# Decoder layer with 32 experts: down-weight layout, combine behind the gate/up matmuls, and load order

**Trace summary.** One profiled execution on the slowest core, in us unless ns is written; L12 is line 12 of the kernel. 1 busy time (PEld: TensorE's weight loads), 2 busy tenths in 40 slices (PEclk: granted clock), 3 DMA queues, 4 the chain that ended last, 5 costly groups with the idle time before them and its releaser, 6 DMA issues.

```text
span 1456.8 us, 22843 instructions
## 1 busy us (share of the span) xinstructions
PE 1315.7 (90%) x7958; PEld 631.6 (43%) x7958; DVE 442.2 (30%) x862; ACT 230.5 (16%) x537; POOL 230.5 (16%) x468
## 2 busy tenths in 40 slices
PE   7998788999889899999989999898999988899993
PEld 5787564776646233333333333322333333233331
DVE  1124543321452722232322322221222212222225
ACT  1125443121320210011010110100010100010102
POOL 2000000001011321122121121211121211121202
PEclk9999799999999899999999999999999999999997
DMA  9326247533488899999999999999999999999994
GB/s 293 119 91 209 84 151 283 177 116 116 149 290 349 345 376 419 421 420 421 421 421 401 387 422 420 421 421 421 393 393 421 421 420 421 421 373 412 422 420 183
DMA packets 101072, 483.17 MB, mean 332 GB/s; under 512 B 7978, under 2 KB 40930, under 8 KB 51618
## 3 DMA queue, kind: packets, MB, share of 16 engines
q1 hardware_dynamic: 98994, 475.30, 81.7%
q0 software_dynamic: 1952, 6.59, 1.3%
q10 hardware_dynamic: 48, 0.13, 0.0%
HBM read 476.35 MB, written 5.64 MB: 331 GB/s over the span
## 4 chain that ended last, share of the span: by engine, by line
PE 62%; SPq 16%; DMA 10%; DVE 5%; issue 4%; ACT 2%; POOL 0%; DVEq 0%; ACTq 0%; POOLq 0%
PE bank L1050 17%; PE bank L532 11%; SPq L1159 9%; PE bank L1087 7%; DMA area<-in_w_gu 5%; SPq L1161 5%; PE bank L1013 4%; PE bank L541 4%; PE bank L999 3%; PE bank L522 3%; PE bank L953 2%; DMA area<-in_w_down 2%; DMA ring<-in_w_gu 2%; PE bank L1091 2%; PE bank L1002 1%
## 5 line engine op out<-in xcount | busy, mean ns | idle before, releaser
L1050 PE MATMUL bank<-ring,area 128*32 128x256 f32 (+1 forms) x2304 | 314.8, 478 | 23.2 <-DMA ring<-in_w_gu 21.5
L2311 DVE TENSOR_TENSOR area<-area,bank 128x512 f32<-128x512 f32 (+1 forms) x180 | 114.3, 684 | 383.1 <-PE bank L999 380.5
L1050 PEld LDWEIGHTS bank<-ring,area 128*32 128x32 f32 (+1 forms) x2304 | 113.2, 122 | 207.3 <-issue 143.1
L1446 ACT ACTIVATE area<-bank 128x512 f32<-128x512 f32 (+4 forms) x295 | 120.5, 437 | 445.5 <-PE bank L1087 160.5
L1087 PE MATMUL bank<-ring,area 128*64 128x512 f32 x640 | 146.2, 597 | 14.7 <-issue 14.7
L532 PE MATMUL bank<-ring 128*128 128x288 f32 x512 | 130.0, 411 | 4.2 <-PE bank L532 3.4
L1050 PE MATMUL bank<-area 128*32 128x256 f32 (+1 forms) x832 | 114.4, 485 | 4.8 <-DMA area<-in_w_gu 4.5
L532 PEld LDWEIGHTS bank<-ring 128*128 128x128 f32 x512 | 97.4, 192 | 35.1 <-issue 7.9
L1013 PE MATMUL bank<-area 128*64 128x512 f32 (+1 forms) x432 | 108.2, 619 | 1.6 <-DVE area L2205 1.5
L1388 POOL COPY area<-area 96x64 bf16 x35 | 8.2, 235 | 640.8 <-PE bank L1069 640.6
L1765 ACT ACTIVATE area<-area 128x512 f32<-128x512 f32 (+1 forms) x35 | 19.1, 545 | 551.3 <-DVE area L2325 551.3
(11 more groups left out here) (255 smaller groups left out, 1161.1 us busy)
## 6 DMA issues: line engine op xcount, KB each, us to landing
ring<-in_w_gu SPq DMA_DIRECT2D x192, 1024.0 KB, 20.2
ring<-in_w_down SPq DMA_DIRECT2D x96, 1024.0 KB, 24.4
area<-in_w_gu SPq DMA_DIRECT2D x64, 1024.0 KB, 22.4
area<-in_w_down SPq DMA_DIRECT2D x32, 1024.0 KB, 16.3
ring<-in_w_in SPq DMA_DIRECT2D x12, 1024.0 KB, 9.0
ring<-in_w_mkv SPq DMA_DIRECT2D x8, 1024.0 KB, 10.5
ring<-in_cache_k SPq DMA_DIRECT2D x16, 512.0 KB, 5.1
ring<-in_cache_v SPq DMA_DIRECT2D x16, 512.0 KB, 5.6
```

The costliest lines, as they stand in the source:

```text
L1050: last = pe.matmul(bank[1 + j][kind * t:kind * t + kind, 0:width], xgT[:, k, 0:kind], w[:, D * j + width * t:D * j + width * t + width], s ...
L1446: return act.activation(out, in_, ACT.Copy, scale=scale)
L2311: dve.tensor_tensor(a, a, ps, ALU.add).then_inc(added, 1)
```

**Starting point.**

| | before |
|---|---|
| time, median of 3 runs | 1458.69 us (1457.96 to 1460.69) |
| the profiled execution, its own time | 1458.69 us |
| span of the profile | 1456.8 us |
| TensorE matmul busy | 1315.7 us (90%) |
| VectorE busy | 442.2 us (30%) |
| ScalarE busy | 230.5 us (16%) |
| GpSimd busy | 230.5 us (16%) |
| DMA | 483.17 MB, mean 332 GB/s |
| granted TensorE clock, mean | 0.974 |

**Computes.**

```python
def moe_ffn(h, w_router, b_router, w_gu, b_gu, w_down, b_down):
    logits = jnp.matmul(h, w_router, preferred_element_type=F32) + b_router
    top_val, top_e = lax.top_k(logits, TOP_K)              # 4 of 32
    gates = jax.nn.softmax(top_val, axis=-1)
    ...
    def expert_block(a):
        xi, e = a
        gate, up = jnp.split(xi @ w_gu[e] + b_gu[e], 2, axis=-1)   # w_gu[e]: 1024 x 2048
        gate = jnp.minimum(gate, SWIGLU_LIMIT)
        up = jnp.clip(up, -SWIGLU_LIMIT, SWIGLU_LIMIT)
        act = (up + 1.0) * gate * jax.nn.sigmoid(SWIGLU_ALPHA * gate)
        return act @ w_down[e] + b_down[e]                         # w_down[e]: 1024 x 1024
    ...
    out = jnp.zeros((t + 1, d), F32).at[row_tok].add(yb.astype(F32) * row_gate[:, None])
```

**Modification.**

- The down weights: partition p of a chunk held rows 2p and 2p+1 of its 256 rows (one piece of 8 KB); now it holds rows p and 128+p (two pieces of 4 KB). The activations are turned in blocks of neighbouring columns to match.
- TensorE: combine moves from behind gate/up chunk 4 to behind the last gate/up chunk; the turning of the activations moves from behind the gather to right behind combine.
- ScalarE copies the turned activations before it copies the turned selection, and VectorE computes the activations before it does the five adds.
- SyncE requests the four chunks of slots 12 to 15 after those of slots 2 to 5 and not before them.
- GpSimd requests the scale and shift of the second LayerNorm earlier, in the cross-attention.

```diff
         def dn_src(e, j):
-            return A["w_down"][0, bass.ds(e, 1), 256 * j:256 * j + 256, :].rearrange("a (p r) n -> p (a r) n", p=P)
+            return A["w_down"][0, bass.ds(e, 1), 256 * j:256 * j + 256, :].rearrange("a (r p) n -> p (a r) n", p=P)
...
                     if k < KB - 1:
                         last.then_inc(chunk_used, 1)
-                    if k == 4:
-                        pe.wait_ge(y_ready, n + 1)
-                        pe.wait_ge(selT_ready, n + 1)
-                        pe.wait_ge(added, n * 5 + 1)
-                        combine()
                     if k == 3:
...
                 last.then_inc(gu_done, 1)
+                pe.wait_ge(y_ready, n + 1)
+                pe.wait_ge(selT_ready, n + 1)
+                pe.wait_ge(added, n * 5 + 1)
+                combine()
+                pe.wait_ge(act_ready, n + 1)
+                for j in range(width // P):
+                    last = pe.transpose(bank[3][:, P * j:P * j + P], act_s[:, P * j:P * j + P], C("ident"))
+                last.then_inc(act_turned, 1)
                 pe.wait_ge(added, n * 5 + 2)
...
                 gather().then_inc(picked, 1)
-                pe.wait_ge(act_ready, n + 1)
-                by_row = act_s[:, 0:width].rearrange("p (i x r) -> p i r x", x=P, r=2)
-                for j in range(width // P):
-                    last = pe.transpose(bank[3][:, P * j:P * j + P], by_row[:, j // 2, j % 2, :], C("ident"))
-                last.then_inc(act_turned, 1)
...
             for i in range(EARLY):
-                if i == 2:
-                    sp.wait_ge(bias_split, 1)
-                    for late in range(RING, ALL):
-                        chunk(1, late)
                 sp.wait_ge(item_used, len(ITEMS) - EARLY + i + 1)
                 chunk(0, i)
+            sp.wait_ge(bias_split, 1)
+            for i in range(RING, ALL):
+                chunk(1, i)
...
             await_fill(pool, ("mst", 1))
+            pool.wait_ge(s_scored, 8)
+            pool.wait_ge(keys_stored, 16 * 2)
+            for i, name in enumerate(("ln2_g", "ln2_b")):
+                pool.dma_start(ln2[:, i, :], A[name].broadcast_to([P, D])).then_inc(ln2_in, 16)
...
             pool.sem_inc(moe_ready, 1)
-            pool.wait_ge(y2_full, 1)
-            pool.wait_ge(keys_stored, 16 * 2)
-            for i, name in enumerate(("ln2_g", "ln2_b")):
-                pool.dma_start(ln2[:, i, :], A[name].broadcast_to([P, D])).then_inc(ln2_in, 16)
...
                 act.wait_ge(sig_in, n + 1)
                 act.activation(sig_s[:, 0:width], gate_s[:, 0:width], ACT.Sigmoid, scale=SW_ALPHA).then_inc(sig_ready, 1)
+                act.wait_ge(act_turned, n + 1)
+                copy(actT[:, 0:width // P, :], bank[3][:, 0:width].rearrange("p (a b) -> p a b", b=P)).then_inc(actT_ready, 1)
                 act.wait_ge(sel_turned, n + 2)
                 copy(selT, bank[5][:, 0:NPT])
...
-                act.wait_ge(act_turned, n + 1)
-                copy(actT[:, 0:width // P, :], bank[3][:, 0:width].rearrange("p (a b) -> p a b", b=P)).then_inc(actT_ready, 1)
...
-                add_outputs(n)
                 dve.wait_ge(gu_done, n + 1)
...
                 dve.tensor_tensor(act_s[:, cols], up_s[:, cols], sig_s[:, cols], ALU.mult).then_inc(act_ready, 1)
+                add_outputs(n)
                 seats_scale(n + 1)
```

**Forecast.** The prediction took TensorE and the weight stream as nearly matched in the expert stage. It summed -11 us (shorter passes), +12 (4 KB pieces) and +1 (the end) to +2 us, so 1461 us, range 1450 to 1470.

**After the run.** Slower: a run takes 1.0% more time than it did.

| | before | after |
|---|---|---|
| time, median | 1458.33 us (1454.58 to 1460.69) | 1473.32 us (1470.5 to 1475.46) |
| the profiled execution, its own time | 1458.69 us | 1475.48 us |
| span of the profile | 1456.8 us | 1473.7 us |
| ratio after to before | | 1.010, interval 1.0079 to 1.0121 |

What follows compares the result with a forecast made beforehand.

Steps and rivals of the forecast that it cites:

- LN2 loads: Loads of the second LayerNorm's scale and shift, requested earlier: moving them was forecast to be worth nothing.
- the smaller pieces: Down weights in the expert stage: 4 KB pieces stream at about 407 GB/s, costing 11 us, perhaps up to 14.
- The step that failed: Expert stage: shorter TensorE passes, 16 us over 36 passes, win back 10 to 12 us where the ring is full.
- new waits for VectorE: Expert passes: short TensorE waits for VectorE's adds, forecast to take 0.2 to 0.3 us, leaving 0.45 us gained.
- the 14 us that are lost there: Six late slices of the expert stage: DMA rate short of 421 GB/s by 167 in all, counted as 14 us.
- 1 us for the end: End of the kernel: the last down chunk may find TensorE 1 us late.
- Late chunks: Four chunks requested later: DMA idle near 440 to 470 us, absorbed by some 17 us of slack to 546 us.
- The rival in the prediction: Expert stage: 4 KB pieces stream as fast as 8 KB ones, leaving the gain alone, 1449 us; no separate chance given.

**Why the prediction was wrong.**

The prediction gave 1461 us (range 1450 to 1470), 2 us slower. Measured were 1473.3 us, 15 us slower. Each of the four parts of the change was made alone in the kernel before. By its ratio, the down weights in 4 KB pieces cost 8.3 us, the combine behind the last gate/up chunk 4.4 us, the earlier LN2 loads 3.4 us and the later requests for four chunks -0.4 us. Their sum, 15.7 us, is the whole effect within its interval (11.5 to 17.6 us). Each part is known to within 2 to 3 us only.

**The main cause of the slowdown: the weight stream is cut into smaller pieces, and it is the limit of most of the expert stage.** Where DMA is busy all the time the stream moves 415 to 418 GB/s where it moved 419 to 422, for the same bytes in 16384 more packets. An expert's 12.58 MB take 12.58/0.421 = 29.9 us before and 12.58/0.417 = 30.2 us after, 0.3 us more, times 32 experts about 9 us. With the layout changed alone the kernel took 8.3 us more. A kernel that kept every row in its old place and only fetched each down chunk as two requests of 4 KB pieces lost the same 8.3 us by its ratio (1465.5 against 1457.7 us). So it is the smaller pieces that cost, and not which rows a partition holds.

What a packet costs can be estimated. With the layout changed alone the queue was busy for 82.4% of 1462.1 us and before for 81.7% of 1456.8 us. That is 14.6 us more on each of 16 engines, about 14 ns of an engine's busy time for each added packet (13 to 16 with shares rounded to 0.1%). Of the kernel's time it is less: 8.3 us x 16 / 16384 is about 8 ns. The Trainium skill, page "DMA: Bandwidth & Descriptors", section Bandwidth, puts the floor of a 4 KB load issued from GpSimd down to its 64 packets, about 10.5 ns each. That is the elapsed time of one small load on another path, so it bears out that a packet has a price of its own, and not the size of the price here.

The prediction had the smaller pieces at 11 to 14 us and counted 12. It was right in kind and too large, because it took the rate of a stretch in which the caches are loaded in 4 KB pieces, 411 GB/s, and scaled it down to 407 for its busy share (1.02 against 1.01). The plain rate gives 134.2/0.411 - 134.2/0.421 = 7.8 us for the 134.2 MB of down weights, close to what was measured.

**The step that failed: that 10 to 12 us would come back from TensorE's shorter passes.** The prediction held that moving the combine behind the last gate/up chunk shortens each pass of TensorE, and that this is won back where the stream falls short of its full rate. The pass did get shorter, and by more than was counted: from 29.9 to 29.1 us for a wide one, where 0.45 us was expected. The 0.2 to 0.3 us of new waits for VectorE that the prediction took off are not seen: in the stretch from 600 to 640 us TensorE is busy for 39.87 us of 40. With half of the gate/up stream left out, so that TensorE never waits for weights, the new order is 26.8 us faster (1380.9 against 1407.7 us). With the full stream the same edit makes the kernel 4.4 us slower by its ratio (1461.5 against 1457.2 us). The time saved turns into waits for weights: those of TensorE in the expert stage grew from 31.8 to 56.5 us with the whole change, as the 22.7 us of holes ahead of the down matmuls closed.

The stream falls short of its rate in three stretches of the expert stage, near 800, 1050 and 1300 us, in which the slots for weights are all full and TensorE is the limit. The prediction laid TensorE's gain over all 36 passes against the 14 us that are lost there. But just ahead of each of these stretches TensorE had caught up with the stream and waited for weights (it was busy for 33.2, 32.6 and 32.1 us of 40 before the change), so its earlier gains are gone by then, and only the passes of the stretch itself count.

**What was missed on top: the combine had been nearly free where it stood.** Where TensorE has caught up it works 1.9 us on a gate/up chunk of a wide pass, or 1.1 us on one of a narrow pass, and a chunk takes 2.5 us to arrive. A chunk of a wide pass with the whole change (start, duration, instructions, idle before):

```profile
1405.70 1.94 PE L1050 MATMUL bank<-area 128*64 128x512 f32 x8 [0.56 <-DMA area<-in_w_gu]
```

Before the change the combine (2.9 us) stood behind chunk 4, and the gaps ahead of the three chunks that followed took up about 1.8 us of it in a wide pass and all of it in a narrow one. Behind the last chunk there is only one gap left to fill, that of the activation, so the way from the last gate/up chunk to the end of the pass grew. In the last pass it went from 12.0 to 13.6 us with this edit alone (to the final combine): 0.93 us for the combine and 0.64 us for matmuls at a lower clock. The prediction had 1 us for the end, which fits the first of these.

With this edit alone the stream also lost 6, 6 and 3 GB/s more over 80 us in the three stretches in which the slots are full, 2.8 us in all. 1.6 and 2.8 us make up the 4.4 us. By the DMA packets of the profiled executions, the kernel with the layout changed alone falls 7.1 us behind the kernel before between 538 and 1421 us, and the one with the whole change 10.1 us. The 3.0 us between them are close to the same loss. It fits a pass that ends later, counted from the arrival of its last gate/up chunk, and so frees its slots later. That this is the reason is a reading of these numbers; no run tests it apart. The prediction had nothing for it.

**The clock at the end.** With the whole change the last pass lost more in the profiled execution. Its last stretches, with TensorE's busy time second, its granted clock (third from the end) and the DMA share and rate:

```profile
1420.00:1435.00 15.00, 9.81 (x133) 3.94 (x128) 0.45 (x1) 0.60 (x1) 0.00 (x0) 1.00 1.01 419
1435.00:1440.00 5.00, 4.19 (x22) 1.78 (x24) 1.75 (x5) 0.42 (x1) 0.00 (x0) 0.50 1.02 406
```

TensorE had been idle for a third of the 15 us from 1420 us on, waiting for gate/up chunks, and was then granted 0.50, that is 1.2 GHz. The combine, now behind the last chunk, took 3.71 and 1.17 us in the chain of waits where it takes 1.92 and 0.98 at 2.4 GHz:

```profile
1437.74 3.71 PE bank L999 x8
1441.46 1.17 PE bank L1002 x4
```

From the last gate/up chunk to the final combine this execution took 1451.55 - 1435.81 = 15.7 us, against 12.0 us before. Of these 3.7 us the lower clock is 2.9 us: 0.9 in the matmuls on the last chunk (1.94 against 1.07 us), 1.8 and 0.2 in the combine. The rest, 0.9 us, is the moved combine itself, as with that edit alone. The clock in the last pass is known from one execution of each kernel only.

**LN2 loads: "worth nothing" was wrong.** The prediction put this term at nothing and gave no reason. The loads (the scale and shift of the second LayerNorm) carry 1 MB and now run beside the loads of the cross-attention's output weights, for which TensorE was already waiting. Moved alone, they lengthened that wait from 3.64 to 7.65 us, and the kernel took 3.4 us more; with the whole change the wait was 7.22 us. Where they stood before, they were requested from 440.75 us on, when TensorE was already working on these weights, and ran beside the first expert weights, which have time to spare, as the next paragraph shows.

**Late chunks: absorbed, as predicted.** The prediction held that requesting four of the first expert chunks later costs nothing. With the four requests moved alone the stream gave 97 GB/s less in one 40 us stretch and 102 more in the next (421 against 319), and the time did not change (ratio 0.9997, 0.9986 to 1.0009).

**The rival in the prediction**, that 4 KB pieces stream as fast as 8 KB ones, did not come to pass: 417 against 421 GB/s from 600 to 640 us with the layout changed alone.

**What to carry to other kernels.**

When compute and a stream are nearly matched and a buffer lies between them, a saving on compute counts only in stretches where the buffer is full, and it is lost wherever compute catches up with the stream. Look for waits on the stream in every stretch before summing a gain over all passes. Work that can run while data arrives is best left between the arrivals: moved behind the last of them it is no longer hidden, and here it cost 4.4 us. A load that nothing is waiting for can still cost time if it is put beside one that something is waiting for: 1 MB cost 3.4 us. And once the stream is the limit, a rate that is 1% lower is paid in full.

**What the runs showed of the hardware.**

Pieces of 4 KB and of 8 KB do not stream alike at a full share of DMA: with a third of the bytes cut from 8 KB to 4 KB pieces the rate was 415 to 418 GB/s and not 419 to 422. With the whole change the granted clock fell to 0.50 within the last pass, from 1435 us on, though TensorE had had no wait longer than 1.5 us there, only waits of 1.2 to 1.4 us ahead of each chunk. The prediction did not have this. With the order inside a pass changed alone it was 0.50 between 1420 and 1425 us; in the kernel before it stayed at 1.00 from 1400 to 1440 us. TensorE's timeline with the whole change:

```profile
1430.80 1.07 PE L1050 MATMUL bank<-ring,area 128*32 128x256 f32 x16 [1.42 <-DMA ring<-in_w_gu]
1433.30 1.07 PE L1050 MATMUL bank<-ring,area 128*32 128x256 f32 x16 [1.43 <-DMA ring<-in_w_gu]
1435.81 1.94 PE L1050 MATMUL bank<-ring,area 128*32 128x256 f32 x16 [1.44 <-DMA ring<-in_w_gu]
```

The same work, 16 matmuls on one chunk, takes 1.07 us twice and then 1.94 us.
